# Two attention-normalisation scratch sets, and the post step of the layer tail split into an early and a late half

## The chip, the cores and the metric

One Trainium2 chip, all 8 cores, one launch. Each core works on 1,024 prompt frames (plus a halo of the frames before) and on two of the sixteen sample streams; the cores don't talk to each other. The metric is the device time in microseconds of the slowest core.

## The reference, cut to what matters

Two layers, each closed by `x <- LayerNorm(alpha * x + mixer(x))`, width 2048:

```
s = einsum(q, k) * scale            # 32 heads, 8 KV heads, window of 3 chunks of 64
p = exp(s - m) / (sum(exp(s - m)) + exp(sink - m))
y = (einsum(p, v) * silu(g)) @ attn_w_out
x1 = layer_norm(alpha * x + y, post_ln_g[0], post_ln_b[0])

u, g = glu(x1 @ conv_w_in)
c = layer_norm(causal_depthwise_conv_31(u) + b_dw)
y = (silu(c) * silu(g)) @ conv_w_out
out = layer_norm(alpha * x1 + y, post_ln_g[1], post_ln_b[1])
```

## The kernel before, in words

The program is written instruction by instruction for five in-order engines through a small scheduler, `Sched`. `op` (L88) and `dma` (L103) take lists of tokens (`Tk`) that are read and written, put a `wait_ge` in front of the instruction on its own engine for each producer or reader that has to be done (`_deps`, L56), and then issue it. Nothing is reordered: each engine's queue has the order in which the Python code emits. A DMA's waits stand in the queue of the engine that issues it (SP or POOL).

Six stages with barriers between them:
- Projection (L277 to L420): x is loaded, transposed to B1, multiplied by ten 512-column blocks of w_in; q goes to B2, k to KT, v to V, silu(g) to SG.
- Attention (L423 to L570): 76 items (19 query chunks of 64 or 16 frames, 4 pairs of KV heads each). `emit_S(k+1)` is emitted ahead of `emit_PV(k)`. `emit_PV` (L526) runs eight matmuls into pO and pD (two buffers each, `bi = k % 2`), then on DVE Dsb = pD + esk (L544), rD = 1/Dsb (DVE reciprocal L549 for even k; ACT Ln and Exp, L551 and L553, for odd k), og = pO * rD (L555), and on POOL the product of og and SG into B1 (L558). Dsb, rD and og have one buffer each. POOL's queue begins the stage with DMA issues: three weight blocks WB, then ck16 and Vc (L445 to L451).
- Attention tail (L574 to L631): `layer_tail` with `postC`.
- Convolution in-projection (L741 to L791), depthwise convolution as matmuls with diagonals (L817 on), channel LayerNorm.
- Last tail (L917 on): `layer_tail` with `postE`, tiles as before but shifted by 64 rows, the ninth with 62 rows.

`layer_tail` (L640) goes over nine tiles of 128 rows. For tile i it emits, in this order: `xload` of the residual rows into x32[bi] (SP, 1 MB, two buffers); four groups of 16 matmuls (TensorE) into pC[0..3], each followed by the DVE instruction z32 = alpha*x32 + pC (scalar_tensor_tensor, "STT", L653); statistics (DVE, L662 and L665), square root (ACT, L667), reciprocal and normalise (DVE, L669 and L670), times lnG and plus lnB (POOL, L673 and L675), all on z32[bi]; and then the *pending* post of tile i-1. The post of the last tile follows the loop.

`postC` (L602) is: store z32 to the scratch x1s in HBM (SP), cast z32 to bf16 in x1b (ACT, L604, one buffer), 16 transposes of x1b (TensorE, L609), and a copy to B2 (DVE, L615). `postE` (L960) is only the store of z32 to the output (SP). In the trace the tensors of the attention tail are x, z, pC and W; those of the last tail x32e, z32e, pCe and W4e.

So SP's queue has load 1, load 2, store 1, load 3, store 2, and so on, where each store waits for POOL's L675 of its tile.

Of the kernel before, what the change touches and what calls it, by code (L numbers as in the profile page):

```python
# [5 lines left out]
F32 = mybir.dt.float32  # L6
BF = mybir.dt.bfloat16
# [135 lines left out]
def build_nc():  # L143
# [44 lines left out]
    def sb(name, shape, dt, stack=None):  # L188
        return (stack or es_all).enter_context(nc.sbuf_tensor(name, list(shape), dt))
# [4 lines left out]
    with es_all:  # L194
# [58 lines left out]
        with ExitStack() as esAB:  # L253
# [168 lines left out]
            if DEBUG_PHASES >= 2:  # L422
                with ExitStack() as esB:  # L423
# [1 line left out]
                    P2 = [sb("P2_%d" % i, [128, 512], BF, esB) for i in range(2)]  # L425
                    tP1 = [Tk(), Tk()]
                    tP2 = [Tk(), Tk()]
                    Dsb = sb("Dsb", [128, 256], F32, esB)
                    rD = sb("rD", [128, 256], F32, esB)
                    og = sb("og", [128, 256], F32, esB)  # L430
                    tDsb, trD, tog = Tk(), Tk(), Tk()
                    ck16 = [sb("ck16_%d" % i, [128, 512], BF, esB) for i in range(2)]
                    tck = [Tk(), Tk()]
                    KTc = sb("KTc", [128, 4, 2, 128], BF, esB)
# [91 lines left out]
                    def emit_PV(k):  # L526
                        I = items[k]
                        bi = k % 2
                        nq, n4, pb, jj, qc0 = I["nq"], 4 * I["nq"], I["pb"], I["jj"], I["qc0"]

                        def mmPV(t):
                            for h in range(2):
                                hs = slice(h * 64, (h + 1) * 64)
                                cs = slice(jj * 128 + h * 64, jj * 128 + (h + 1) * 64)
                                p1 = P1[bi][:, h * n4:(h + 1) * n4]
                                p2 = P2[bi][:, h * n4:(h + 1) * n4]
                                t.matmul(pO[bi][hs, 0:n4], lhsT=I["V1"](cs), rhs=p1, start=True, stop=False)  # L537
                                t.matmul(pO[bi][hs, 0:n4], lhsT=I["V2"](cs), rhs=p2, start=False, stop=True)
                                t.matmul(pD[bi][hs, 0:n4], lhsT=onesb[:, 0:64], rhs=p1, start=True, stop=False)
                                ins = t.matmul(pD[bi][hs, 0:n4], lhsT=onesb[:, 0:64], rhs=p2, start=False, stop=True)  # L540
                            return ins
                        S.op("pe", mmPV, R=I["rdeps"] + [tP1[bi], tP2[bi]], W=[tO[bi], tD[bi]])
                        esb = esk[:, jj * 4:(jj + 1) * 4].unsqueeze(2).broadcast_to([128, 4, nq])
                        S.op("dve", lambda v: v.tensor_tensor(  # L544
                            out=Dsb[:, 0:n4].rearrange("p (g q) -> p g q", g=4),
                            in0=pD[bi][:, 0:n4].rearrange("p (g q) -> p g q", g=4), in1=esb, op=OP.add),
                            R=[tD[bi], tC], W=[tDsb])
                        if k % 2 == 0:
                            S.op("dve", lambda v: v.reciprocal(out=rD[:, 0:n4], in_=Dsb[:, 0:n4]), R=[tDsb], W=[trD])  # L549
                        else:  # L550
                            S.op("act", lambda a: a.activation(out=rD[:, 0:n4], in_=Dsb[:, 0:n4], func=AF.Ln),  # L551
                                 R=[tDsb], W=[trD])
                            S.op("act", lambda a: a.activation(out=rD[:, 0:n4], in_=rD[:, 0:n4], func=AF.Exp,  # L553
                                                               scale=-1.0), W=[trD])
                        S.op("dve", lambda v: v.tensor_tensor(  # L555
                            out=og[:, 0:n4], in0=pO[bi][:, 0:n4], in1=rD[:, 0:n4], op=OP.mult),
                            R=[tO[bi], trD], W=[tog])
                        S.op("pool", lambda g: g.tensor_tensor(  # L558
                            out=B1[:, jj * 4:(jj + 1) * 4, 128 + qc0:128 + qc0 + nq],
                            in0=og[:, 0:n4].rearrange("p (g q) -> p g q", g=4),  # L560
                            in1=SG[:, jj * 4:(jj + 1) * 4, qc0:qc0 + nq], op=OP.mult),
                            R=[tog, tSG], W=[tB1[I["qtile"]]])
# [11 lines left out]
        if DEBUG_PHASES >= 3:  # L574
            with ExitStack() as esC:
                W4 = sb("W4", [128, 16, 512], BF, esC)
                S.dma("pool", W4[:], waout[:, 1536:2048].rearrange("(k p) n -> p k n", p=128), W=[tWB[3]])
                Wc = [WB[:, :, 0:512], WB[:, :, 512:1024], WB[:, :, 1024:1536], W4[:]]
                lnG = sb("lnG", [128, 2048], F32, esC)
                lnB = sb("lnB", [128, 2048], F32, esC)  # L580
                tLN = Tk()
                S.dma("sp", lnG[:], plgd[0], W=[tLN])
                S.dma("sp", lnB[:], plbd[0], W=[tLN])
                x32 = [sb("x32_%d" % i, [128, 2048], F32, esC) for i in range(2)]
                z32 = [sb("z32_%d" % i, [128, 2048], F32, esC) for i in range(2)]
                x1b = sb("x1b", [128, 2048], BF, esC)
                tx32 = [Tk(), Tk()]
                tz32 = [Tk(), Tk()]
                tx1b = Tk()
                stt = sb("stt", [128, 4, 6], F32, esC)  # L590
                mv = sb("mv", [128, 2], F32, esC)
                sd = sb("sd", [128, 1], F32, esC)
                rstd = sb("rstd", [128, 1], F32, esC)
                tst = Tk()
                pC = [ps("pC%d" % i, [128, 512], F32, esC) for i in range(4)]
                tpC = [Tk(True) for _ in range(4)]
                pT = ps("pTc", [128, 2048], BF, esC)
                tpT = Tk(True)
                def xloadC(i, dst, tk):
                    S.dma("sp", dst[:], xcat[i * 128:(i + 1) * 128, :], W=[tk])  # L600

                def postC(i, bi):  # L602
                    S.dma("sp", x1s[(i - 1) * 128:i * 128, :], z32[bi][:], R=[tz32[bi]], W=[tX1S[i]])
                    S.op("act", lambda a: a.activation(out=x1b[:], in_=z32[bi][:], func=AF.Copy),  # L604
                         R=[tz32[bi]], W=[tx1b])

                    def trx(t):
                        for kk in range(16):
                            ins = t.transpose(out=pT[:, kk * 128:(kk + 1) * 128], in_=x1b[:, kk * 128:(kk + 1) * 128],  # L609
                                              identity=identb[:])  # L610
                        return ins
                    S.op("pe", trx, R=[tx1b, tC], W=[tpT])
                    pv = pT[:].rearrange("p (k n) -> p k n", k=16)
                    if i < 9:
                        S.op("dve", lambda v: v.tensor_copy(out=B2[:, :, (i - 1) * 128:i * 128], in_=pv),  # L615
                             R=[tpT], W=[tX1T])
                    else:
                        def ev9(v):
                            v.tensor_copy(out=B2[:, :, 1024:1088], in_=pv[:, :, 0:64])
                            v.tensor_copy(out=B2[:, :, 1118:1134], in_=pv[:, :, 64:80])  # L620
                            return v.tensor_copy(out=B2[:, :, 1164:1180], in_=pv[:, :, 96:112])
                        S.op("dve", ev9, R=[tpT], W=[tX1T])
                for tk in tB2:
                    tX1T.r.extend(tk.r)
                    if tk.w is not None:
                        tX1T.r.append(tk.w)
                S.op("dve", lambda v: v.memset(B2[:, :, 1088:1184], 0.0), W=[tX1T])
                layer_tail(nc, S, tiles=[(i, i * 128, 128) for i in range(1, 10)], actT=B1,
                           tact=lambda i: [tB1[i]], Wc=Wc, tW=tWB, xload=xloadC, x32=x32, tx32=tx32,
                           z32=z32, tz32=tz32, pC=pC, tpC=tpC, lnG=lnG, lnB=lnB, tLN=tLN, stt=stt, mv=mv,  # L630
                           sd=sd, rstd=rstd, tst=tst, epst=epst, tC=tC, post=postC)  # L631
# [8 lines left out]
def layer_tail(nc, S, tiles, actT, tact, Wc, tW, xload, x32, tx32, z32, tz32, pC, tpC, lnG, lnB, tLN,  # L640
               stt, mv, sd, rstd, tst, epst, tC, post):
    pending = None
    for n_, (i, c0, m) in enumerate(tiles):
# [16 lines left out]
        def stats(v, bi=bi, m=m):  # L660
            for cg in range(4):
# [12 lines left out]
                                                          in1=lnG[0:m, :], op=OP.mult), R=[tLN], W=[tz32[bi]])  # L674
        S.op("pool", lambda g, bi=bi, m=m: g.tensor_tensor(out=z32[bi][0:m, :], in0=z32[bi][0:m, :],  # L675
                                                          in1=lnB[0:m, :], op=OP.add), R=[tLN], W=[tz32[bi]])
        if prev_pending is not None:
            prev_pending()
        pending = (lambda i=i, bi=bi: post(i, bi))
    if pending is not None:  # L680
        pending()

# [4 lines left out]
def phase_D(nc, S, sb, ps, L):  # L687
# [24 lines left out]
    with ExitStack() as esD:  # L712
# [204 lines left out]
        with ExitStack() as esE:  # L917
# [39 lines left out]
                    S.dma("sp", dst[0:16, :], x1s[1088:1104, :], W=[tk])  # L957
                    S.dma("sp", dst[46:62, :], x1s[1120:1136, :], W=[tk])

            def postE(m, bi):  # L960
                if m < 8:
                    S.dma("sp", y_p[128 * m:128 * (m + 1), :], z32[bi][:], R=[tz32[bi]], is_output=True)
                else:
# [135 lines left out]
```

How the kernel before makes its waits and increments, by code:

```python
    def _wait(self, e, tok):  # L46
        if tok is None:
            return
        sem, val = tok
        key = id(sem)
        if e["waited"].get(key, 0) >= val:
            return
        e["h"].wait_ge(sem, val)
        e["waited"][key] = val
# [33 lines left out]
    def op(self, en, fn, R=(), W=()):  # L88
        self.nops += 1
        if self.nops > self.limit:
            return None
        e = self.eng[en]
        W = list(W) + [t for t in R if t.excl]
        R = [t for t in R if not t.excl]
        self._deps(e, R, W)
        ins = fn(e["h"])
        e["cnt"] += 1
        ins.then_inc(e["sem"], 1)
        tok = (e["sem"], e["cnt"])
        self._commit(tok, R, W)
        return tok
# [1 line left out]
    def dma(self, en, out, in_, R=(), W=(), is_output=False):  # L103
        self.nops += 1
        if self.nops > self.limit:
            return None
        e = self.eng[en]
        self._deps(e, R, W)
        slot = e["dsems"][e["dnext"] % len(e["dsems"])]
        e["dnext"] += 1
        if slot[1] > 0:
            self._wait(e, (slot[0], slot[1]))
        e["h"].dma_start(out=out, in_=in_).then_inc(slot[0], 16)
        slot[1] += 16
        tok = (slot[0], slot[1])
        self._commit(tok, R, W)
        if is_output:
            self.out_tokens.append(tok)
        return tok
```

## Time and profile before

| | us |
|---|---|
| three runs | 1829.33, 1868.88, 1898.81 |
| median | 1868.88 |
| profiled execution, own time | 1832.0 |
| its span (slowest core, core 5) | 1831.0 |
| spans of all cores | 1784.9 to 1831.0 |
| TensorE busy | 1421.5 (78%) |
| POOL, DVE, ACT busy | 519.4, 481.6, 466.3 |
| attention | 476 to 676 |
| attention tail | 676 to 912 |
| last tail (from the first pCe matmul) | 1687 to 1831 |

Times below are microseconds from the start of the span of core 5. "Busy" is a share of one engine's time; a wait is the idle time of an engine in front of an instruction, with the instruction that ended it. A DMA's landing time goes from its issue on the queue to the arrival of its last byte.

### The profile page before, as it was taken

To read this page: it belongs to the slowest core of one execution; us is meant where nothing else is said; L and a number is where in the kernel's file an instruction comes from. 1 tells how busy PE (TensorE), PEld (TensorE's weight loads), DVE (VectorE), ACT (ScalarE), POOL (GpSimd) and SP (SyncE) were. 2 spreads that over 40 slices of the span, in tenths; PEclk is the share of its full clock that TensorE was granted. 3 is DMA by queue.
4 is the path that set the end of the run, shared out by engine and by line. 5 is a ranking of instruction groups with operands and counts; after the bars stand their busy time and mean duration, and the time that the engine had idled before them with its cause. 6 is when DMAs were issued, how large, how long until landed. Compare 5 with 4: busy or idle time off the path is not lost.

```text
span 1831.0 us, 22259 instructions; the slowest of 8 cores (1784.9 to 1831.0 us)
## 1 busy us (share of the span) xinstructions
PE 1421.5 (78%) x8108; PEld 709.6 (39%) x8108; DVE 481.6 (26%) x1046; ACT 466.3 (25%) x677; POOL 519.4 (28%) x770
## 2 busy tenths in 40 slices
PE   0389999999466665777479999999789999503995
PEld 0344444455233332333235555555434444201442
DVE  0122222000066643333200000000112222483443
ACT  0111111111266640000124444444412222131000
POOL 1011111000122222333400000000188887052466
PEclk9999778999755557888779999999989999756998
DMA  9705332430660024333195555550090000005332
GB/s 144 117 3 68 54 51 43 71 52 1 85 85 1 1 40 123 115 93 92 55 143 73 69 70 70 64 61 15 9 131 1 1 1 1 1 0 107 134 139 104
DMA packets 80324, 113.75 MB, mean 62 GB/s; under 512 B 3069, under 2 KB 73469, under 8 KB 75101
## 3 DMA queue, kind: packets, MB, share of 16 engines
q0 software_dynamic: 72192, 68.68, 28.8%
q1 hardware_dynamic: 8023, 43.64, 7.5%
q8 instruction: 66, 1.08, 0.2%
q14 instruction: 43, 0.35, 0.1%
HBM read 161.74 MB, written 20.40 MB: 99 GB/s over the span
## 4 chain that ended last, share of the span: by engine, by line
PE 72%; DVE 10%; DMA 9%; POOL 3%; issue 3%; ACT 3%; DVEq 0%; ACTq 0%; POOLq 0%; SPq 0%; another core or an unknown queue 0%
PE pc L834 13%; PE psA L341 12%; PE pa L765 7%; PE pC L649 7%; PE pg L765 7%; PE pb L765 7%; PE psA L411 7%; PE pCe L649 7%; DMA xb<-xcat 4%; DVE rD L549 3%; DMA W<-waout 2%; DMA WB<-waout 1%; DVE Dsb L544 1%; DVE stt L662 1%; DMA WB<-cwin 1%
## 5 line engine op out<-in xcount | busy, mean ns | idle before, releaser
L834 PE MATMUL pc<-U,diag 128*128 128x512 bf16 (+1 forms) x1488 | 237.1, 322 | 17.9 <-POOL diag L822 17.9
L341 PE MATMUL psA<-WB,B 128*128 128x512 bf16 x896 | 227.3, 422 | 2.4 <-issue 2.4
L822 POOL TENSOR_SCALAR diag<-identb,wdws 128x128 bf16<-128x128 bf16 x496 | 186.6, 396 | 44.0 <-PE pc L834 43.9
L834 PEld LDWEIGHTS pc<-U,diag 128*128 128x128 bf16 x1488 | 117.4, 97 | 137.7 <-issue 20.3
L341 PEld LDWEIGHTS psA<-WB,B 128*128 128x128 bf16 x896 | 94.6, 106 | 127.7 <-issue 89.5
L765 PE MATMUL pa<-B,WB 128*128 128x512 bf16 (+1 forms) x768 | 137.7, 333 | 3.2 <-DMA WB<-cwin 3.2
L765 PE MATMUL pg<-B,WB 128*128 128x512 bf16 (+1 forms) x768 | 135.6, 330 | 0.0
L765 PE MATMUL pb<-B,WB 128*128 128x512 bf16 (+1 forms) x768 | 135.6, 330 | 0.0
L411 PE MATMUL psA<-B,WB 128*128 128x512 bf16 (+1 forms) x768 | 125.0, 326 | 0.0
L771 DVE TENSOR_TENSOR U<-pa,sig 128x512 bf16<-128x512 f32 (+1 forms) x48 | 27.3, 568 | 355.1 <-ACT sig L769 355.1
L649 PE MATMUL pC<-WB,B 128*128 128x512 bf16 x432 | 109.0, 418 | 3.0 <-POOL B L558 3.0
L785 POOL CAST U<-stT 128x30 bf16<-128x30 f32 x16 | 3.3, 204 | 377.1 <-DVE U L771 377.1
L769 ACT ACT_TABLE_LOAD x48 | 61.6, 1283 | 190.0 <-PE pb L765 190.0
L649 PE MATMUL pCe<-WB,B 128*128 128x512 bf16 (+1 forms) x432 | 94.8, 379 | 0.0
L765 PEld LDWEIGHTS pa<-B,WB 128*128 128x128 bf16 x768 | 68.3, 98 | 65.3 <-issue 6.1
L765 PEld LDWEIGHTS pg<-B,WB 128*128 128x128 bf16 x768 | 67.9, 98 | 60.4
L765 PEld LDWEIGHTS pb<-B,WB 128*128 128x128 bf16 x768 | 67.9, 98 | 60.4
L411 PEld LDWEIGHTS psA<-B,WB 128*128 128x128 bf16 x768 | 64.5, 98 | 60.6
L537 PE MATMUL pO<-P,V 128*64 128x256 bf16 x136 | 29.3, 404 | 73.4 <-DVE og L555 36.3
L558 POOL TENSOR_TENSOR B<-og,SG 128x256 bf16<-128x256 f32 (+1 forms) x76 | 47.9, 631 | 126.1 <-DVE og L555 118.5
L944 PE MATMUL pU<-ident,utail 128*16 128x128 f32 (+1 forms) x48 | 9.0, 368 | 95.8 <-POOL B L912 80.3
L673 POOL TENSOR_TENSOR z<-z,lnG 128x2048 f32<-128x2048 f32 x9 | 40.5, 4504 | 145.7 <-DVE z L670 145.7
(131 smaller groups left out, 1667.1 us busy)
## 6 DMA issues: line engine op xcount, KB each, us to landing
WB<-cwin POOLq DMA_DIRECT2D x16, 1536.0 KB, 16.2
WB<-wina POOLq DMA_DIRECT2D x10, 2048.0 KB, 18.3
x<-xcat SPq DMA_DIRECT2D x9, 1024.0 KB, 9.2
x1s<-z SPq DMA_DIRECT2D x9, 1024.0 KB, 6.1
x32e<-x1s SPq DMA_DIRECT2D x8, 1024.0 KB, 7.2
y_p<-z32e SPq DMA_DIRECT2D x8, 1024.0 KB, 4.7
WB<-waout POOLq DMA_DIRECT2D x3, 2048.0 KB, 34.8
WB<-cwout POOLq DMA_DIRECT2D x3, 2048.0 KB, 30.2
```

What stands on the lines that cost most here:

```text
L341: ins = t.matmul(psA[pa][:], lhsT=B1[:, kk, i * 128:(i + 1) * 128], rhs=Wt[:, kk, :], start=(kk == 0), stop=(kk == 15))
L411: ins = t.matmul(psA[pa][:, 0:n], lhsT=Wt[:, kk, c * 128:(c + 1) * 128], rhs=B1[:, kk, c0:c0 + n], start=(kk == 0), stop=(kk == 15))
L537: t.matmul(pO[bi][hs, 0:n4], lhsT=I["V1"](cs), rhs=p1, start=True, stop=False)
L549: S.op("dve", lambda v: v.reciprocal(out=rD[:, 0:n4], in_=Dsb[:, 0:n4]), R=[tDsb], W=[trD])
L558: S.op("pool", lambda g: g.tensor_tensor(out=B1[:, jj * 4:(jj + 1) * 4, 128 + qc0:128 + qc0 + nq], in0=og[:, 0:n4].rearrange("p (g q) -> p ...
L649: ins = t.matmul(pC[cg][0:m, :], lhsT=actT[:, kk, c0:c0 + m], rhs=Wc[cg][:, kk, :], start=(kk == 0), stop=(kk == 15))
L673: S.op("pool", lambda g, bi=bi, m=m: g.tensor_tensor(out=z32[bi][0:m, :], in0=z32[bi][0:m, :], in1=lnG[0:m, :], op=OP.mult), R=[tLN], W=[t ...
L765: ins = t.matmul(pp[bi][:, 0:n], lhsT=Wt[:, kk, part * 128:(part + 1) * 128], rhs=B2[:, kk, c0:c0 + n], start=(kk == 0), stop=(kk == 15))
L769: S.op("act", lambda a, bi=bi, n=n: a.activation(out=sig32[bi][:, 0:n], in_=pb_[bi][:, 0:n], func=AF.Sigmoid), R=[tpb[bi]], W=[tsig[bi]])
L771: S.op("dve", lambda v, bi=bi, n=n, c0=c0, ct=ct: v.tensor_tensor(out=U16[:, ct, c0:c0 + n], in0=pa[bi][:, 0:n], in1=sig32[bi][:, 0:n], op ...
L822: ins = g.tensor_scalar(out=diag[d][:, tap, :], in0=identb[:], scalar1=wdw[:, ct, tap:tap + 1], scalar2=1.0, op0=OP.mult, op1=OP.mult)
L834: ins = t.matmul(pc[bi][:, 0:n], lhsT=diag[d][:, tap, :], rhs=U16[:, ct, o0 + tap - 30:o0 + tap - 30 + n], start=(tap == 0), stop=(tap == 30))
```

## The change

Attention: Dsb, rD and og become two buffers each, taken by `bi = k % 2`, each with its own tokens. `layer_tail` calls the post step twice: `post(i, bi, "early")` right after POOL's instructions of the same tile, and `post(i, bi, "late")` where the pending post was. `postC` puts the store to x1s and the ACT cast in the early half and the transposes with their copy in the late half, with two x1b buffers (`i % 2`). `postE` puts its store in the early half and nothing in the late one.

```diff
-                    Dsb = sb("Dsb", [128, 256], F32, esB)
-                    rD = sb("rD", [128, 256], F32, esB)
-                    og = sb("og", [128, 256], F32, esB)
-                    tDsb, trD, tog = Tk(), Tk(), Tk()
+                    Dsb2 = [sb("Dsb%d" % i, [128, 256], F32, esB) for i in range(2)]
+                    rD2 = [sb("rD%d" % i, [128, 256], F32, esB) for i in range(2)]
+                    og2 = [sb("og%d" % i, [128, 256], F32, esB) for i in range(2)]
+                    tDsb2, trD2, tog2 = [Tk(), Tk()], [Tk(), Tk()], [Tk(), Tk()]
...
+                        Dsb, rD, og = Dsb2[bi], rD2[bi], og2[bi]
+                        tDsb, trD, tog = tDsb2[bi], trD2[bi], tog2[bi]
...
-                x1b = sb("x1b", [128, 2048], BF, esC)
+                x1b = [sb("x1b%d" % i, [128, 2048], BF, esC) for i in range(2)]
...
-                def postC(i, bi):
-                    S.dma("sp", x1s[(i - 1) * 128:i * 128, :], z32[bi][:], R=[tz32[bi]], W=[tX1S[i]])
-                    S.op("act", lambda a: a.activation(out=x1b[:], in_=z32[bi][:], func=AF.Copy),
-                         R=[tz32[bi]], W=[tx1b])
+                def postC(i, bi, when):
+                    if when == "early":
+                        S.dma("sp", x1s[(i - 1) * 128:i * 128, :], z32[bi][:], R=[tz32[bi]], W=[tX1S[i]])
+                        S.op("act", lambda a: a.activation(out=x1b[i % 2][:], in_=z32[bi][:], func=AF.Copy),
+                             R=[tz32[bi]], W=[tx1b[i % 2]])
+                        return
...
-                    S.op("pe", trx, R=[tx1b, tC], W=[tpT])
+                    S.op("pe", trx, R=[tx1b[i % 2], tC], W=[tpT])
...
+        post(i, bi, "early")
         if prev_pending is not None:
             prev_pending()
-        pending = (lambda i=i, bi=bi: post(i, bi))
+        pending = (lambda i=i, bi=bi: post(i, bi, "late"))
...
-            def postE(m, bi):
+            def postE(m, bi, when):
+                if when == "late":
+                    return
                 if m < 8:
                     S.dma("sp", y_p[128 * m:128 * (m + 1), :], z32[bi][:], R=[tz32[bi]], is_output=True)
```

## Rows read from the trace of the kernel before

**Rows 1.** Page, chain that ended last, share of the span by engine.
```profile
PE 72%; DVE 10%; DMA 9%; POOL 3%; issue 3%; ACT 3%; DVEq 0%; ACTq 0%; POOLq 0%; SPq 0%; another core or an unknown queue 0%
```

**Rows 2.** Busy time by stage: stretch, length, busy us (instructions) per engine, granted clock, DMA.
```profile
712.00:905.00 193.00, 137.16 (x640) 65.74 (x638) 70.62 (x104) 18.43 (x18) 80.42 (x18) 0.85 0.28 82
1687.00:1813.00 126.00, 125.12 (x580) 57.23 (x577) 60.88 (x93) 3.66 (x9) 71.92 (x16) 1.00 0.36 129
```

**Rows 3.** Waits in 712:905, of PE and of SP: total us, times, longest.
```profile
PE pTc L609 <- ACT x1b L604: 49.4, 8, 6.2
SPq L53 <- POOL z L675: 191.9, 8, 44.8
```

**Rows 4.** Timeline of one tile of the attention tail: start, duration, engine, instruction [idle].
```profile
771.77 0.69 DVE L653 SCALAR_TENSOR_TENSOR z<-x,pC 128x512 f32<-128x512 f32 x1 [2.77 <-PE pC L649]
777.86 1.86 PE L609 MATMUL pTc<-identb,x1b 128*128 128x128 bf16 x16 [6.20 <-ACT x1b L604]
782.30 4.50 POOL L675 TENSOR_TENSOR z<-z,lnB 128x2048 f32<-128x2048 f32 x1
786.88 0.33 SPq L113 DMA_DIRECT2D x1s<-z  x1
787.36 0.33 SPq L113 DMA_DIRECT2D x<-xcat  x1
```

**Rows 5.** Attention: waits in 498:676, and two og multiplies in the timeline.
```profile
DVE og L555 <- POOL B L558: 18.1, 2, 18.0
...
501.98 0.42 DVE L555 TENSOR_TENSOR og<-pO,rD 128x256 f32<-128x256 f32 x1 [17.96 <-POOL B L558]
504.77 0.42 DVE L555 TENSOR_TENSOR og<-pO,rD 128x256 f32<-128x256 f32 x1 [0.17 <-DVE rD L549]
```

**Rows 6.** Timeline of the attention tail: last STT of tiles 2 and 9, a load.
```profile
725.90 0.69 DVE L653 SCALAR_TENSOR_TENSOR z<-x,pC 128x512 f32<-128x512 f32 x1 [2.77 <-PE pC L649]
728.97 0.33 SPq L113 DMA_DIRECT2D x<-xcat  x1
...
890.63 0.69 DVE L653 SCALAR_TENSOR_TENSOR z<-x,pC 128x512 f32<-128x512 f32 x1 [2.76 <-PE pC L649]
```

**Rows 7.** Landing times: issues in 712:905 and 1700:1811; core 0, tile x.
```profile
x<-xcat SPq DMA_DIRECT2D x7, 1024.0 KB, 9.0
...
x32e<-x1s SPq DMA_DIRECT2D x6, 1024.0 KB, 7.2
y_p<-z32e SPq DMA_DIRECT2D x7, 1024.0 KB, 4.7
...
DMA to landing us min/median/max: 6.8/6.8/16.9
```

**Rows 8.** Timeline of the last tail, DVE and SP.
```profile
1715.42 0.69 DVE L653 SCALAR_TENSOR_TENSOR z32e<-x32e,pCe 128x512 f32<-128x512 f32 x1 [2.77 <-PE pCe L649]
1718.54 0.32 SPq L113 DMA_DIRECT2D x32e<-x1s  x1
1726.80 0.69 DVE L653 SCALAR_TENSOR_TENSOR z32e<-x32e,pCe 128x512 f32<-128x512 f32 x1 [5.63 <-DMA x32e<-x1s]
1729.38 0.69 DVE L653 SCALAR_TENSOR_TENSOR z32e<-x32e,pCe 128x512 f32<-128x512 f32 x1 [0.17 <-DVE z32e L653]
1800.16 5.29 SPq L113 DMA_DIRECT2D x32e<-x1s  x2
1808.10 0.68 DVE L653 SCALAR_TENSOR_TENSOR z32e<-x32e,pCe 62x512 f32<-62x512 f32 x1 [4.06 <-DMA x32e<-x1s]
1812.23 0.68 DVE L653 SCALAR_TENSOR_TENSOR z32e<-x32e,pCe 62x512 f32<-62x512 f32 x1 [1.75 <-PE pCe L649]
```

**Rows 9.** Clock after a long and after a short idle: stretches, and PE's timeline.
```profile
705.44:712.00 6.56, 6.56 (x17) 2.32 (x18) 0.00 (x0) 0.00 (x0) 0.00 (x0) 0.55 0.01 2
740.00:748.30 8.30, 8.30 (x39) 3.59 (x37) 1.38 (x2) 0.00 (x0) 0.94 (x1) 1.00 0.76 249
...
705.44 6.53 PE L649 MATMUL pC<-W,B 128*128 128x512 bf16 x16 [16.64 <-DMA W<-waout]
```

More of the change, by code:

```diff
@@ L585, in build_nc @@
                 z32 = [sb("z32_%d" % i, [128, 2048], F32, esC) for i in range(2)]
-                x1b = sb("x1b", [128, 2048], BF, esC)
+                x1b = [sb("x1b%d" % i, [128, 2048], BF, esC) for i in range(2)]
                 tx32 = [Tk(), Tk()]
                 tz32 = [Tk(), Tk()]
-                tx1b = Tk()
+                tx1b = [Tk(), Tk()]
                 stt = sb("stt", [128, 4, 6], F32, esC)
@@ L600, in xloadC @@
                     S.dma("sp", dst[:], xcat[i * 128:(i + 1) * 128, :], W=[tk])
-                def postC(i, bi):
-                    S.dma("sp", x1s[(i - 1) * 128:i * 128, :], z32[bi][:], R=[tz32[bi]], W=[tX1S[i]])
-                    S.op("act", lambda a: a.activation(out=x1b[:], in_=z32[bi][:], func=AF.Copy),
-                         R=[tz32[bi]], W=[tx1b])
+                def postC(i, bi, when):
[4 more added lines that the diff above has]
+                        return
                     def trx(t):
                         for kk in range(16):
-                            ins = t.transpose(out=pT[:, kk * 128:(kk + 1) * 128], in_=x1b[:, kk * 128:(kk + 1) * 128],
-                                              identity=identb[:])
+                            ins = t.transpose(out=pT[:, kk * 128:(kk + 1) * 128],
+                                              in_=x1b[i % 2][:, kk * 128:(kk + 1) * 128], identity=identb[:])
                         return ins
-                    S.op("pe", trx, R=[tx1b, tC], W=[tpT])
+                    S.op("pe", trx, R=[tx1b[i % 2], tC], W=[tpT])
                     pv = pT[:].rearrange("p (k n) -> p k n", k=16)
```

## The prediction, made before the change was run

> **What bounds the kernel now.** I read the chain that ended last first: TensorE holds 72% of it [rows 1], so a change pays only where it shortens TensorE's chain, and costs as soon as it puts something longer beside it. Then the busy time of the two stages that call layer_tail [rows 2]: in the attention tail (pC) TensorE works 137.2 of 193 us, in the last tail (pCe) 125.1 of 126 us. So the first has gaps that an edit could close and the second has none: there it can only lose. The waits name the gaps of the first: the transposes of x1b wait eight times for ACT, 49.4 us, and on SP's queue eight waits for POOL's second multiply-add pass hold 191.9 us [rows 3]. That SP spends almost the whole stage in that wait is harmless today, because the load behind it is for two tiles later. One tile in order of time [rows 4] gives every step of the loop.
>
> **Part 1, attention scratch.** Two of the 76 og multiplies wait for POOL's reader of og, 18.1 us in all, and one wait is 18.0 us of it [rows 5]. It is a start-up wait: POOL is held by its own DMA issues, so its first multiply is late and item 1 can't write og. In steady state og never waits for POOL for long, and the rewrites of Dsb and rD are covered by the order of DVE itself: og of the item before has already waited for rD. So the double buffer buys one item at the start: item 1 runs during the wait, and item 2 takes item 1's place at 501.98. The og of item 2 starts now at 504.77, so 2.8 us go [rows 5]. Bounds: 0 (item 2's chain ends late in another way) and 5.6 us (two items). I take -2.8. What is late next is POOL's first multiply, as before.
>
> **Part 2, the transposes' stall in the attention tail.** Now x1b of tile i-1 stands on ACT behind the square root of tile i, and TensorE waits from the end of tile i's matmuls until that copy is done: 6.20 us before each transpose group [rows 4], 49.4 us over eight [rows 3]. With the copy issued early, x1b of tile i-1 is done 2 us after POOL ends, long before TensorE finishes tile i. That wait goes. The second x1b buffer is needed for nothing else. If TensorE stayed the bound, the period of a tile would fall from 23.53 us (725.90 to 890.63, seven tiles [rows 6]) to 17.3 us.
>
> **Part 3, what the early half does to SP's queue.** SP is in order: it issues nothing while its front instruction waits. Now the order is load 1, load 2, store 1, load 3, store 2: each load waits for POOL of the tile two back. After the change it is load 1, store 1, load 2, store 2, load 3: load n+1 stands behind the store of tile n, which waits for POOL of tile n. The prefetch is gone, and a closed loop appears: last scalar_tensor_tensor (STT) of tile n, statistics, root, normalise, two POOL passes, store issued, load issued, load landed, first STT of tile n+1. Its terms:
> - last STT to the issue of the next load: 771.77 to 787.36, 15.6 us, of which POOL's two passes of 4.5 are more than half [rows 4].
> - landing of the load, issued 0.5 us behind a store of the same size: 9.0 us in this core's attention tail, 7.2 us in its last tail, 6.8 us on core 0 [rows 7]. I take this core's own two numbers, since it is the slowest core.
> - four STTs back to back when the load is what they wait for: 1726.80 to 1729.38, 2.6 us from first to last [rows 8].
> Period: 15.6 + 9.0 + 2.6 = 27.2 us in the attention tail, 15.6 + 7.2 + 2.6 = 25.4 us in the last tail. TensorE's part of a tile in the first tail is 23.5 less the 6.2 of waiting, 17.3 us with 1.9 of transposes in it [rows 4, 6]; it lies beside that with some 9 us to spare, so it stops being the bound in both.
>
> Attention tail: the load after store 1 is issued at 728.97 [rows 6]; it will be tile 2's. It lands at 738.0, the last STT of tile 2 is at 740.6 instead of 725.90: +14.7. Seven more tiles at 27.2 instead of 23.53: +25.5. Together +40.1 us; the 49.4 us of part 2 are inside this (they were in the 23.53) and are swallowed. Behind the last tile the same chain follows in both kernels.
>
> Last tail: here the early half gives nothing back, as there are no transposes. The load behind the first store is issued at 1718.54; as tile 1's it lands at 1725.7, last STT 1728.3 instead of 1715.42: +12.9. The period now is (1812.23 - 1715.42)/7 = 13.8 us [rows 8]; six tiles at 25.4 add 69.4. The last tile has two small loads one after the other, 1800.16 to the first STT at 1808.10, so 15.6 + 7.9 + 2.6 = 26.1 and +12.3. Together +94.6 us.
>
> Sum on the profiled execution, whose own time is 1832.0 (span 1831.0): 1832.0 - 2.8 + 40.1 + 94.6 = 1963.9 us. The three runs shown lie at 1829 to 1899 with the median 1868.9, 37 us above the profiled one, and what spreads them will be there again, though less of the new kernel hangs on TensorE's clock. I add about a quarter of the 37 and name 1974.
> Ends of the terms: landing of 6.8 us in both tails gives +22.5 and +91.8 and, with 5.6 off in attention, 1941. Landing of 9.0 and 8.26 us (1718.54 to the STT at 1726.80 that waited for it [rows 8]) and nothing from attention gives 1832 + 40 + 102 = 1974; on top of either come up to 37 us of spread.
>
> A rule for the landing: rows 7 show 6.8 to 9.0 us for 1 MB that shares the engines with a store of 1 MB. The Trainium skill (DMA: Bandwidth & Descriptors, section on the anatomy of one DMA) fits about 2.0 us plus bytes over 436 GB/s on the GpSimd path. As an estimate by that page a lone load takes 4.4 us and the pair 6.8 us; core 0's row agrees with the pair, this core's rows are above it, and the sum by the pair would be 1944. The same page (Rules for kernel authors) wants a DMA issued early and waited for late, which is what part 3 gives up.
>
> **Rivals.**
> - *The transposes' gain wins* (faster). If the loads were not felt, the attention tail would lose its 49.4 us: 1832 - 2.8 - 49.4 = 1780. The place is SP's queue, the price is the load's landing. In the attention tail the point is a landing under 23.5 - 15.6 - 2.6 = 5.3 us; in the last tail 15.6 + 2.6 = 18.2 us is over 13.8 with a landing of zero. For the whole gain the loads must not stand behind the store at all. For it: the gap is real [rows 3]. Against: the order of SP's queue, and 6.8 us as the lowest landing [rows 7]. 4%.
> - *Fast landings*: without TensorE's pace the cores drift apart and a load takes the 4.7 us of a 1 MB output store [rows 7]. Then the period is 22.9 in both: +10.4 - 4.4 in the first tail, 10.4 + 54.5 + 12.3 in the last, 1912. For it: loads and stores of eight cores no longer coincide. Against: the store is still 0.5 us ahead. 8%.
> - *TensorE goes down to 1.2 GHz for whole tiles*, as it now idles some 9 us of 27. The first 16 matmuls after a long idle take 6.53 us at granted 0.55 [rows 9], so a tile would be 26.1; with 1.9 of transposes and 0.7 of the first STT 28.7 against 27.2, and 26.8 against 25.4: +22 us, 1986. Against: later in a tile, after a gap of 6.2 us, the granted clock is back at 1.00, the 2.4 GHz level [rows 9]. The Trainium skill (TensorE: Matmul & The Clock Gate, Why this matters for your kernels) lets a matmul burst run cold after a DMA wait of such a length; by it only the start of each tile would be, which is covered. 6%.
> - *Slow landings*: 10 us or more in both, since every core now has its load on the path: 1 us more on 8 loads and 2.8 on 7, 28 us, 1992 and up. For it: 9.0 here against 6.8 on core 0 [rows 7], so a core can be well above another. Against: as many bytes in more time. 8%.
>
> **How the numbers follow.** The forecast (both tails bound by their loads, at landings between 6.8 and 10 us) has 72%, the rivals 4, 8, 6 and 8, and 2% is left for a result within 2% of before (about what a measurement of this kernel can tell from no change), where both effects would be halved. All but the first and the last are slower by over 2%: slower 0.94, same 0.02, faster 0.04. Range: 1932 (a little under the lower end) to 2015 (the upper end plus the spread).
>
> **What would show it.** In the changed profile: no wait of the x1b transposes for ACT; instead the first STT of every tile but the first waits for the load, in both tails; the time from a store's issue to the next load's is 0.5 us, and the period of stores 25 to 27 us in both; the pCe stage grows from 126 to about 220 us while TensorE's busy time in it stays near 125; the granted clock there falls. The og wait in attention moves from item 1 to item 2. Wrong would be: stores 17 us apart, or loads issued ahead of the store.

## The result, and the profile after

The changed kernel is slower: 1943.4 us in the median of nine runs, before 1846.0 of ten; ratio 1.0567, 95% interval [1.0506, 1.0629]. The ratio is taken over the executions in which the cores of neither die were slowed at a lower granted clock, and the medians over all of them, so the ratio stands for about +104 us while the medians lie 97 apart. The forecast was 1974 (1932 to 2015), slower with 0.94.

The profiled execution of the changed kernel took 1961.9 us (span 1960.8, core 6). Two of its cores spent 498 and 499 us in the projection and six 446 to 450, where the kernel before has two at 476 and six at 446 to 453, so spans are not compared below but stages. A stage is cut at DMA issues on SP's queue: attention from the first nk_s store to the load of lnG, first tail from there to the load of st, last tail from the load of lnGe to the end. Range over the eight cores, and mean:

```
us                  projection    attention            first tail           convolution    last tail
before              446 to 476    197.3-200.1, 198.7   232.2-236.2, 234.6   742 to 751     163.3-168.4, 166.3
after               446 to 499    192.2-194.1, 193.1   254.6-256.2, 255.2   743 to 750     257.3-261.2, 259.0
after less before                         -5.6                 +20.6                              +92.7
forecast                                  -2.8                 +40.1                              +94.6
```

The three differences add to +107.7 us, which closes with the +104 to some 4 us. The code of the projection and the convolution is untouched.

The page's chain by engine answers to [rows 1]: TensorE holds 54% instead of 72%, DMA 14 instead of 9, POOL 10 instead of 3.

```profile
PE 54%; DMA 14%; DVE 14%; POOL 10%; issue 4%; ACT 3%; DVEq 0%; SPq 0%; ACTq 0%; POOLq 0%; another core or an unknown queue 0%
```

The waits of the first tail on core 6, in total us, times, longest, answer to [rows 3]:

```profile
DVE z L657 <- DMA x<-xcat: 128.4, 8, 17.1
ACT x1b L607 <- POOL z L679: 100.8, 9, 11.2
...
PE pTc L613 <- ACT x1b L607: 50.3, 9, 23.5
PE pC L653 <- DVE z L657: 33.6, 7, 5.2
```

Every tile but the first waits for its load, 8 times, 128.4 us. TensorE has a wait per tile that was not there before, for the multiply-add (STT) that frees its PSUM bank (33.6 us). And it still waits for the cast: 50.3 us, of which one wait of 23.5 stands before the transposes of the last tile and eight add up to 26.8 (49.4 before, also in eight). The last tail says the same of x32e (here the first tile's wait is counted too):

```profile
DVE z32e L657 <- DMA x32e<-x1s: 142.9, 9, 17.9
...
PE pCe L653 <- DVE z32e L657: 68.3, 7, 11.0
```

One tile of the first tail in order of time (core 6) answers to [rows 4]; read it from the last STT at 802.00:

```profile
792.30 0.33 SPq L113 DMA_DIRECT2D x<-xcat  x1
...
794.12 1.86 PE L613 MATMUL pTc<-identb,x1b 128*128 128x128 bf16 x16 [2.47 <-ACT x1b L607]
799.42 0.69 DVE L657 SCALAR_TENSOR_TENSOR z<-x,pC 128x512 f32<-128x512 f32 x1 [15.85 <-DMA x<-xcat]
...
800.25 12.55 PE L653 MATMUL pC<-WB,B 128*128 128x512 bf16 x48 [4.27 <-DVE z L657]
...
802.00 0.69 DVE L657 SCALAR_TENSOR_TENSOR z<-x,pC 128x512 f32<-128x512 f32 x1 [0.17 <-DVE z L657]
...
807.88 4.52 POOL L677 TENSOR_TENSOR z<-z,lnG 128x2048 f32<-128x2048 f32 x1 [16.13 <-DVE z L674]
...
812.54 4.51 POOL L679 TENSOR_TENSOR z<-z,lnB 128x2048 f32<-128x2048 f32 x1
...
817.19 0.33 SPq L113 DMA_DIRECT2D x1s<-z  x1
...
817.67 0.33 SPq L113 DMA_DIRECT2D x<-xcat  x1
```

Last STT 802.00 to the next load's issue 817.67 is 15.67 us (15.6 in the forecast). The load before, issued at 792.30, let the first STT go at 799.42, 7.1 us later, which is its landing of 6.8 and 0.3 more. First to last STT is 2.6. The sum is 25.4, and the stores stand at 791.82 and 817.19, 25.4 apart. The loop is the one that the forecast drew, with a shorter landing. The landing times themselves answer to [rows 7]. First the issues in the stretch 742:944 of core 6 (last number, median us to landing), then core 0's lines for tile x and tile x32e:

```profile
x1s<-z SPq DMA_DIRECT2D x8, 1024.0 KB, 4.8
x<-xcat SPq DMA_DIRECT2D x7, 1024.0 KB, 6.8
```

```profile
DMA to landing us min/median/max: 6.8/6.8/12.3
...
DMA to landing us min/median/max: 2.8/6.8/7.1
```

And the busy times of stretches of both tails (the granted clock is the third number from the end) answer to [rows 2]:

```profile
733.00:947.00 214.00, 130.05 (x610) 59.96 (x608) 65.05 (x96) 19.54 (x17) 79.96 (x18) 0.78 0.23 83
1722.00:1942.00 220.00, 139.40 (x581) 60.05 (x578) 60.27 (x92) 3.64 (x9) 72.03 (x16) 0.83 0.22 79
```

The stretch of the last tail went from 126 us to 220 with 139.4 us of TensorE in it instead of 125.1, at a granted clock of 0.83 instead of 1.00. The busy time did not stay near 125 as forecast: in the tile above, the granted clock is 0.50, the 1.2 GHz level, from 800.25 to 803.70, behind the wait of 4.27 us, and 1.00, the 2.4 GHz level, in the last group from 812.64. Beside a load-paced period that costs nothing, as the experiment without POOL's second pass shows.

In attention the og multiply still waits for POOL in the start, one item later (core 0; the kernel before waited 17.15 us at its second og, here at the third), which answers to [rows 5]:

```profile
453.17 0.42 DVE L557 TENSOR_TENSOR og<-pO,rD 128x256 f32<-128x256 f32 x1
...
455.05 0.42 DVE L557 TENSOR_TENSOR og<-pO,rD 128x256 f32<-128x256 f32 x1 [1.12 <-ACT rD L555]
...
469.52 0.42 DVE L557 TENSOR_TENSOR og<-pO,rD 128x256 f32<-128x256 f32 x1 [11.86 <-POOL B L560]
```

### The profile page after: what moved, and what is told of

Read it like the earlier page. It is cut to its first block, busy times and chain, and to the rows that moved or that the text cites. A ratio compares the mean times of both kernels' runs of the same rounds, so it can differ in the third digit from the quotient of the medians.

```text
span 1960.8 us, 22174 instructions; the slowest of 8 cores (1894.4 to 1960.8 us)
## 1 busy us (share of the span) xinstructions
PE 1458.6 (74%) x8108; PEld 714.7 (36%) x8108; DVE 480.8 (25%) x1046; ACT 466.2 (24%) x677; POOL 519.1 (26%) x770
## 4 chain that ended last, share of the span: by engine, by line
PE 54%; DMA 14%; DVE 14%; POOL 10%; issue 4%; ACT 3%; DVEq 0%; SPq 0%; ACTq 0%; POOLq 0%; another core or an unknown queue 0%
PE psA L341 12%; PE pc L839 12%; PE psA L411 7%; PE pa L770 7%; PE pg L770 7%; PE pb L770 7%; DMA xb<-xcat 4%; DVE rD L551 3%; DMA x32e<-x1s 3%; DMA x<-xcat 3%; POOL z L677 2%; POOL z32e L677 2%; POOL z L679 2%; POOL z32e L679 2%; DVE Dsb L546 1%
## 5 line engine op out<-in xcount | busy, mean ns | idle before, releaser
L341 PE MATMUL psA<-WB,B 128*128 128x512 bf16 x896 | 244.4, 445 | 2.4 <-issue 2.4
L653 PE MATMUL pCe<-WB,B 128*128 128x512 bf16 (+1 forms) x432 | 107.9, 416 | 68.3 <-DVE z32e L657 68.3
L341 PEld LDWEIGHTS psA<-WB,B 128*128 128x128 bf16 x896 | 98.6, 111 | 140.1 <-issue 137.5
L653 PE MATMUL pC<-WB,B 128*128 128x512 bf16 x432 | 111.4, 426 | 36.4 <-DVE z L657 33.6
L411 PE MATMUL psA<-B,WB 128*128 128x512 bf16 (+1 forms) x768 | 131.1, 337 | 0.0
L653 PEld LDWEIGHTS pCe<-WB,B 128*128 128x128 bf16 (+1 forms) x432 | 45.5, 107 | 130.2 <-issue 89.1
L677 POOL TENSOR_TENSOR z32e<-z32e,lnGe 128x2048 f32<-128x2048 f32 (+1 forms) x9 | 40.5, 4503 | 173.6 <-DVE z32e L674 173.6
L383 POOL CAST t<-t 128x512 bf16<-128x512 f32 x46 | 28.2, 613 | 204.6 <-DVE t L379 204.6
```

Of the source, the lines that this page charges most:

```text
L341: ins = t.matmul(psA[pa][:], lhsT=B1[:, kk, i * 128:(i + 1) * 128], rhs=Wt[:, kk, :], start=(kk == 0), stop=(kk == 15))
L383: S.op("pool", lambda g, b3=b3, q16=q16: g.tensor_copy(out=t16[q16][:], in_=t32[b3][:]), R=[tt32[b3]], W=[tt16[q16]])
L411: ins = t.matmul(psA[pa][:, 0:n], lhsT=Wt[:, kk, c * 128:(c + 1) * 128], rhs=B1[:, kk, c0:c0 + n], start=(kk == 0), stop=(kk == 15))
L653: ins = t.matmul(pC[cg][0:m, :], lhsT=actT[:, kk, c0:c0 + m], rhs=Wc[cg][:, kk, :], start=(kk == 0), stop=(kk == 15))
```

## The experiments

Stage lengths are means over the eight cores, cut as above; the ranges are given where they matter.

### Attention: which of the three buffers

```diff
-                    og = sb("og", [128, 256], F32, esB)
+                    og2 = [sb("og%d" % i, [128, 256], F32, esB) for i in range(2)]
...
+                        og, tog = og2[bi], tog2[bi]
```

> The kernel before with two og buffers, Dsb and rD still single. Stage lengths are read on every core (attention, from the first store of that stage to the load of lnG: 197.3 to 200.1 us before, 192.2 to 194.1 after). Theory: og is the only one of the three buffers on which anything waits, so nearly the whole gain of the full double buffer (5.6 us) is here: 193 to 195 us, with the second og multiply 1.9 us behind the first instead of 17.9. Rival: part of the gain comes from Dsb and rD; then this kernel keeps only the 2.8 us of the start-up item, 195.5 to 196.5 us, and the odd items keep their 2.01 us step instead of 1.94.

Measured: attention 193.1 us (191.3 to 194.3), the same as with all three.

```diff
-                    Dsb = sb("Dsb", [128, 256], F32, esB)
-                    rD = sb("rD", [128, 256], F32, esB)
+                    Dsb2 = [sb("Dsb%d" % i, [128, 256], F32, esB) for i in range(2)]
+                    rD2 = [sb("rD%d" % i, [128, 256], F32, esB) for i in range(2)]
```

> The kernel before with two Dsb and two rD buffers, og still single. Theory: nothing waits for these two, attention stays at 197 to 200 us and the second og multiply still waits some 18 us for POOL. Rival: the 0.07 us per odd item come from here; then the attention stage is 2 to 3 us shorter with the start-up wait unchanged.

Measured: 199.0 us (198.4 to 199.7), no gain. The waits of DVE on core 0 in the two kernels, og alone and then Dsb and rD alone:

```profile
DVE og L556 <- POOL B L559: 12.2, 2, 12.0
```

```profile
DVE og L556 <- POOL B L559: 17.8, 2, 17.6
```

So the second og buffer is the whole of the 5.6 us, and the 18.1 us of waits that it was read from give back less than a third. The start times of all 76 og on core 0, counted from the first, in the changed kernel and in the one before, show two parts. The fourth og starts 4.4 us earlier than before; 2.8 of this is the item that runs inside the wait, as forecast, and the rest is POOL's release, which came at 16.35 us after the first og instead of 17.91. That last part can't be counted to the change: in the kernel with og alone the release came at 16.54 us on core 0 and at 18.95 on core 2. From then on each odd item takes 1.94 us instead of 2.01 behind its even one, on 34 pairs 2.3 us. That step is 1.95 in the kernel with og alone too.

### The tails one at a time

The change with the last tail's store back in the late half:

```diff
             def postE(m, bi, when):
-                if when == "late":
+                if when == "early":
                     return
```

> The full change, but the store of the last tail stays where it was (late). Theory (loads held behind early stores, one loop per tail, each by itself): last tail back at 165 to 168 us (258 to 261 with the change), first tail as with the change, 254 to 256 us; whole kernel 92 us shorter than the changed one, about 1850. Rival (TensorE's clock or traffic carried from one stage to the other): the last tail stays above 175.

Measured: first tail 256.2 us (253.4 to 260.5), last tail 165.0 (163.2 to 166.9), whole kernel 1843 to 1847 us. The tails are independent of each other, and 94.0 of the change's microseconds hang on this one line, in a tail whose post step is only that store.

### What the early cast is worth beside late loads

```diff
                     if when == "early":
                         S.dma("sp", x1s[(i - 1) * 128:i * 128, :], z32[bi][:], R=[tz32[bi]], W=[tX1S[i]])
-                        S.op("act", lambda a: a.activation(out=x1b[i % 2][:], in_=z32[bi][:], func=AF.Copy),
-                             R=[tz32[bi]], W=[tx1b[i % 2]])
                         return
+                    S.op("act", lambda a: a.activation(out=x1b[i % 2][:], in_=z32[bi][:], func=AF.Copy),
+                         R=[tz32[bi]], W=[tx1b[i % 2]])
```

> The full change with the ACT cast of the first tail put back into the late half, the stores early in both tails. The transposes wait for the cast behind the square root again. Theory: in a period set by the load (25.3 us) TensorE has room: cast and transposes end 8 us behind the last multiply-add of a tile, 15.7 us of matmuls follow, 23.7 against 25.0 until the last multiply-add of the next, so the first tail stays at 254 to 258 us although the wait of some 6 us per tile is back: its removal is worth nothing here. Rival: the early cast had been worth part of its 49 us even beside the late loads; then this tail grows by 10 us or more, to 265 and above.

Measured: 260.3 us (257.5 to 264.5), between the two. Five cores are above the theory's 258 and none reaches the rival's 265. The margin of 1.3 us was worked with a landing and a clock that not all cores have: on core 5 a group of 16 matmuls took 4.38 us instead of 3.62 in this stage, and a load issued at 825.22 let the STT go at 834.27, 9.05 us later. The two cores with the longest tails, 263.2 and 264.5, are also those with the slowest landings (7.9 us in the median, 6.7 to 7.0 on the others), so a part of the 5 us may be landing. The early cast is worth at most 5 us of its 49 beside late loads, and 44 or more are swallowed (one execution of each kernel).

### What sets the period: POOL's second pass taken out of both kernels

```diff
-        S.op("pool", lambda g, bi=bi, m=m: g.tensor_tensor(out=z32[bi][0:m, :], in0=z32[bi][0:m, :],
-                                                          in1=lnB[0:m, :], op=OP.add), R=[tLN], W=[tz32[bi]])
```

> The full change without POOL's second pass (the addition of the LayerNorm bias is left out in both layers). Theory: POOL's pass of 4.65 us with its gap stands in the loop of the changed kernel, so every tile of both tails gets that much shorter: 9 x 4.65 = 42 us per tail, first tail 213, last tail 217, whole kernel 84 us shorter, about 1858. Rival (TensorE at its lower clock, or traffic, sets the period): the tails move by less than 15 us each.

Measured: first tail 212.7 (-42.5), last tail 217.9 (-41.1), whole kernel 1830.1. Core 0's queue shows the period, 20.6 us between stores instead of 25.4:

```profile
703.62 0.33 SPq L113 DMA_DIRECT2D x1s<-z  x1
704.10 0.33 SPq L113 DMA_DIRECT2D x<-xcat  x1
724.25 0.33 SPq L113 DMA_DIRECT2D x1s<-z  x1
724.73 0.33 SPq L113 DMA_DIRECT2D x<-xcat  x1
```

The whole kernel came out 28 us lower than the 1858 expected. That number was set against 1943, and here all eight cores were through the projection in 446 to 452 us, where the profile of the changed kernel has two cores at 498 and 499.

> The kernel before without POOL's second pass (the same addition is left out). Theory: POOL stands beside TensorE there, only the last tile's pass is on the path: 4.7 us per tail, first tail 229 to 231, last tail 159 to 163. Rival: the pass is on the path of each tile already before the change; then this kernel loses tens of microseconds as the changed one does.

Measured: first tail 230.7 (-3.9), last tail 162.1 (-4.2). The same instruction costs nine passes in the changed kernel and one in the kernel before. TensorE's clock as the cause of the period is out: an edit of POOL alone moved it one for one. Both kernels leave out the addition of the LayerNorm's bias, so they show times only.

### How much of the landing is the store ahead of the load

```diff
+        if n_ + 1 < len(tiles):
+            xload(tiles[n_ + 1][0], x32[1 - bi], tx32[1 - bi], [tz32[bi]])
         post(i, bi, "early")
```

(the load at the head of the loop goes; `xload` gets a list of tokens to read, so that the load still waits for POOL)

> The full change, but behind POOL's last pass of tile n SP issues the load of tile n+1 first and the store of tile n second; the load still waits for POOL. It measures how much of the load's 6.8 us is the store ahead of it. Theory (the two transfers share the engines, the first one goes faster): the first multiply-add follows the load's issue by 5 us instead of 7.1 and the load is issued 0.5 us earlier, so each tile is 2.6 us shorter: first and last tail 234 to 237 us. Rival (the landing is the transfer's own time whatever stands ahead): only the 0.5 us per tile, 251 and 255 us.

Measured: 250.5 and 252.9 us, 4.7 and 6.1 less: the rival's time. SP's queue on core 0, with the load first, then the landing of tile x (loads) and of x1s (its stores and the last tail's loads together), and last the stores to x1s alone (issues in 690:900, median at the end):

```profile
690.39 0.33 SPq L113 DMA_DIRECT2D x<-xcat  x1
690.77 0.42 SPq L113 DMA_DIRECT2D x1s<-z  x1
715.14 0.33 SPq L113 DMA_DIRECT2D x<-xcat  x1
```

```profile
DMA to landing us min/median/max: 6.4/6.7/14.1
...
DMA to landing us min/median/max: 2.7/6.8/8.9
```

```profile
x1s<-z SPq DMA_DIRECT2D x9, 1024.0 KB, 8.6
```

The load takes 6.7 us at the head of the pair as it does behind the store (6.8): it is not faster for being first by 0.4 us, and the gain is the 0.5 us of its issue and little else. The store is what the order moves: 4.8 us when it is first, 8.6 when it is second, and nothing waits for it. The rival's reason is not shown with its time: in a later experiment loads with no store right ahead of them land after 5.1 us on the same core, so 6.7 is not the transfer's own time but that of a load with a store 0.4 us away.

### The loads out of the way

The full change with each load one tile ahead:

```diff
     pending = None
+    xload(tiles[0][0], x32[0], tx32[0])
     for n_, (i, c0, m) in enumerate(tiles):
         bi = n_ % 2
-        xload(i, x32[bi], tx32[bi])
+        if n_ + 1 < len(tiles):
+            xload(tiles[n_ + 1][0], x32[1 - bi], tx32[1 - bi])
```

> The full change, but each tail issues the load of tile n+1 ahead of the matmuls of tile n, so that SP's order is load, load, store, load, store as before the change. Theory (the loss is only the place of the loads; the early cast is a real gain once they are out of the way): no first multiply-add waits for more than 2 us in the mean for its load, the last tail is back at 164 to 168 us, and in the first tail TensorE runs 13.8 us of matmuls and 1.9 of transposes per tile without a pause, so 235 - 8 x (23.5 - 15.7) = 173 us; whole kernel 1832 - 6 - 62 = 1764 us, ratio to before 0.96. Rival (the transposes' stall is replaced by another wait, such as the POOL passes of 9.2 us or the two z32 buffers): first tail above 190 us, whole kernel above 1780.

Measured: first tail 191.9 us, last tail 164.3, whole kernel 1755.6 us, where before has 1828.1 to 1841.2 on that chip (no interval for this pair). The last tail is back where it was or a little under (166.3 before), and the first gains 42.7 us instead of losing 20.6. But 191.9 is not 173: the rival is right that another wait remained. Core 0:

```profile
713.80 0.69 DVE L659 SCALAR_TENSOR_TENSOR z<-x,pC 128x512 f32<-128x512 f32 x1 [2.76 <-PE pC L655]
...
724.35 4.52 POOL L681 TENSOR_TENSOR z<-z,lnB 128x2048 f32<-128x2048 f32 x1
...
728.50 0.69 DVE L659 SCALAR_TENSOR_TENSOR z<-x,pC 128x512 f32<-128x512 f32 x1 [2.76 <-PE pC L655]
...
729.07 1.91 ACT L607 ACTIVATE x1b<-z 128x2048 bf16<-128x2048 f32 x1 [11.25 <-POOL z L681]
...
731.23 1.46 PE L613 MATMUL pTc<-identb,x1b 128*128 128x128 bf16 x16 [2.84 <-ACT x1b L607]
```

The cast of the tile whose last STT is at 713.80 starts at 729.07, when POOL is done, and its transposes run at 731.23. TensorE finished the matmuls of the next tile 2.8 us earlier. So a pair of tiles is paced at 34.1 us by STT, statistics, two POOL passes, cast, transposes and one tile of matmuls, 17.0 us each. The rest of the miss is arithmetic: seven periods of the first tail held the stall, not eight, so the sum with the measured period is 235 - 7 x (23.5 - 17.0) = 189.5 us, and 2.4 us stay without a cause.

With both stores late instead, only the cast early:

> The full change, but with both stores back in the late half: only the cast of the first tail is early. Theory: SP's order is again that of before, so this is the same as issuing the loads ahead: first tail 173 us, last tail 164 to 168, whole kernel about 1764. Rival (an early store is of use by itself, or a late one holds a z32 buffer): 5 us or more behind the kernel with the loads ahead.

Measured: first tail 194.4 (191.6 to 199.7, the two highest on the two cores whose projection took 476 us), last tail 165.1, whole kernel 1751.7 at the lowest. The other six cores have 191.6 to 193.9. An early store is of no use by itself.

With all stores on ACT's queue (`S.dma("act", ...)` in both post functions):

> The full change with all stores of both tails issued from ACT's queue instead of SP's. The stores stay early and wait for POOL there; SP's loads wait for nothing but a free x32 buffer. Theory (it is the place in SP's queue and not the early store that costs): first tail 190 to 194 us and last tail 163 to 168, as with the loads issued ahead. Rival (an early store costs by itself, or its wait on ACT now holds the square root of the next tile): either tail above 200 or 175 us.

Measured: first tail 193.8 (191.4 to 195.0), last tail 165.5 (163.3 to 167.5), 1758.1 us. The stores are as early as in the change and each waits for POOL as there, only in a queue without loads. In their tails 155 us lie between this kernel and the changed one, and nothing differs but the queue of the stores. The loads of the first tail, which no longer start right behind a store, land faster on most cores (issues in 690:830, core 0; the medians of the loads on the other cores are 5.2 to 7.1):

```profile
x1s<-z ACTq DMA_DIRECT2D x8, 1024.0 KB, 4.3
x<-xcat SPq DMA_DIRECT2D x6, 1024.0 KB, 5.1
```

### A version that beats both

```diff
+        if len(pending) == 2:
+            pending.pop(0)()
         post(i, bi, "early")
-        if prev_pending is not None:
-            prev_pending()
-        pending = (lambda i=i, bi=bi: post(i, bi, "late"))
-    if pending is not None:
-        pending()
+        pending.append(lambda i=i, bi=bi: post(i, bi, "late"))
+    for late in pending:
+        late()
```

(on top of the loads ahead)

> The kernel with the loads ahead, whose late half now comes two tiles behind instead of one (the cast of tile n waits for the transposes of tile n-2, which use the same x1b buffer). In the kernel with the loads ahead a pair of tiles takes 34.1 us, 17.0 each, since the transposes of tile n stand ahead of the matmuls of tile n+2 and their cast ends 17.3 us behind the last multiply-add of tile n, after 15.1 us of matmuls. Theory: with two tiles of distance that wait is gone, TensorE runs 13.8 + 1.4 to 1.9 us per tile, the first tail is 8 to 11 us shorter, 181 to 184 us, last tail unchanged, and the two transposes left over at the end cost 2 to 3 us of that: whole kernel 1745 to 1750 where the kernel with the loads ahead has 1752 to 1756. Rival (the z32 buffers or the loads take over): first tail stays at 190 or more.

Measured: 1732.5 to 1736.1 us in four runs, where before has 1800.2 to 1804.0 in seven on the same chip; ratio 0.9616, 95% interval [0.9600, 0.9632]. First tail 170.5 us (169.8 to 171.3), last tail 165.1. That is 21 us less than with the loads ahead where 8 to 11 were expected. TensorE's timeline of core 0:

```profile
709.91 10.31 PE L655 MATMUL pC<-WB,B 128*128 128x512 bf16 x47
720.06 3.62 PE L655 MATMUL pC<-W,B 128*128 128x512 bf16 x15
723.51 1.06 PE L613 MATMUL pTc<-identb,x1b 128*128 128x128 bf16 x16
724.40 10.52 PE L655 MATMUL pC<-WB,B 128*128 128x512 bf16 x47
```

The transposes are without a wait in front and take 1.06 us from first to last instead of 1.87, since TensorE hardly stops in this stretch (granted clock 1.00 from 682 to 797). A tile with transposes is 14.7 us on the average of the two shown (709.91 to 724.40, then 739.33) instead of 17.0. The last STT of the first and of the ninth tile on core 0, with the loads ahead and then with the late half two tiles behind, show where the 21 us lie:

```profile
678.30 0.69 DVE L659 SCALAR_TENSOR_TENSOR z<-x,pC 128x512 f32<-128x512 f32 x1 [11.35 <-PE pC L655]
...
816.05 0.69 DVE L659 SCALAR_TENSOR_TENSOR z<-x,pC 128x512 f32<-128x512 f32 x1 [2.76 <-PE pC L655]
```

```profile
681.45 0.69 DVE L659 SCALAR_TENSOR_TENSOR z<-x,pC 128x512 f32<-128x512 f32 x1 [10.40 <-PE pC L655]
...
797.32 0.69 DVE L659 SCALAR_TENSOR_TENSOR z<-x,pC 128x512 f32<-128x512 f32 x1 [2.76 <-PE pC L655]
```

Eight tile periods take 115.9 us instead of 137.8. That is 21.9 us, the whole gain: 17.2 us per tile become 14.5, and the first two tiles of the new kernel, which have no transposes yet, take 13.8 each. From the last STT to the load of st both kernels take 20.9 us, so the cost of 2 to 3 us that was expected there for the two transposes left over did not come. The forecast had counted 15.2 to 15.7 us per tile and this cost.

## Why the prediction was right, point by point

- **Part 3, the queue.** The mechanism was right, and so were two of the three terms: 15.6 us from the last STT to the next load (15.67 measured), 2.6 for four STTs (2.6). The kernel with stores on ACT shows the queue's order as the cause, the kernels without POOL's second pass show the loop.
- **The landing** is the term that was mis-sized: 9.0 us in the first tail and 7.2 in the last, measured 6.8 in both. 2.2 us on eight loads are 17.6 of the 19.5 us that the first tail's +40.1 is above the +20.6. I had taken the slowest core's row as a property of the core. It was one of the execution: where the tails are as before, core 3 of one chip had 9.1 us in the first tail of one kernel (Dsb and rD alone) and 6.7 in that of another (og alone), while in the changed kernel all eight cores lie at 6.7 to 6.8. The lower end, 6.8 in both tails, was given and gives +22.5 and +91.8; measured +20.6 and +92.7.
- **The last tail**: +94.6 forecast, +92.7 measured.
- **Part 2, swallowed gain.** Right by and large: at least 44 of 49 us (cast put back: +5). That no wait of the transposes for the cast would be left was wrong: TensorE waits 26.8 us in eight of them. They cost nothing there, since the matmuls behind them wait for an STT and not for the transposes ([4.27 <-DVE z L657] at 800.25). The ninth wait, 23.5 us, is the chain behind the last tile. And the 17.3 us period that part 2 named for a TensorE bound is what the kernel with the loads ahead has (17.0), but by another bound, POOL's passes and the cast.
- **Part 1** named the buffer (og) and the start-up item rightly, 2.8 us, and missed the 0.07 us in every odd item. That -5.6 lies exactly on the end given as "two items" is luck: one item ran inside the wait, and the other half came from the odd items and from when POOL was released.
- **The sum**: +131.9 forecast, +107.7 by stages; of the 24.2 the first tail is 19.5 (17.6 of it the landing), attention 2.8, the last tail 1.9. The 10 us for spread on top were not called for. The measured 1943.4 lies near the lower end of 1941 and in the lowest fifth of the range, whose upper part was held by landings that didn't come.
- **Rivals.** The transposes' gain did not win; it does once the loads are out of the way. TensorE at 1.2 GHz for whole tiles did not happen: on core 6 three groups of a tile took 12.55 us for 48 matmuls at a granted clock of 0.83, and only the start of them ran at 0.50. The slow landings did not come, fast ones of 4.7 us neither.

## What to carry to other kernels

When a step is moved earlier, list what stands behind it in its queue: a store that waits for the end of a tile's chain turns every prefetch behind it into a load on the path, and the price is the chain plus the landing less the old period, here 11.6 us per tile in a stage that had no idle time. Give loads a queue without waits, or issue them ahead of the store by one tile. And after a stall is removed, ask how far the delayed consumer has to stand back: one tile gave 17.0 us per tile, two gave 14.7, the engine's own work.

## What the runs showed of the hardware

- A 1 MB load and a 1 MB store issued 0.4 to 0.5 us apart on SP, the load on the path: the load lands after 6.6 to 6.8 us in either order, the store after 4.8 when it goes first and after 8.6 when it goes second. The Trainium skill (DMA: Bandwidth & Descriptors, anatomy of one DMA) fits one DMA on the GpSimd path, and by that fit 2 MB together are, as an estimate, 6.8 us. The trace agrees for the load behind the store (6.8) and not for the pair in the other order, whose store lands 9.0 us after the load's issue.
- The same pair in the first tail of the kernel before, which is paced by TensorE, lands its load after 6.8 to 9.2 us depending on the core (medians over the tile x), and in the changed kernel after 6.7 to 6.8 on all. The pace alone is not the difference: with the cast put back, also paced by its loads, two cores have 7.9. The cause stays open.
- A multiply of DVE whose result buffer has no pending reader on POOL starts 0.07 us earlier behind ACT's result (steps of 1.94 instead of 2.01 us). That it is the wait itself was argued from the code, not tried alone.
- Sixteen transposes cost TensorE 1.06 us in a stream without pauses (granted clock 1.00), 1.46 behind a wait of 2.84 us (0.67) and 1.86 behind waits of 2.47 and 6.20 us (0.51 and 0.50). So what their place costs depends on the granted clock as well as on the wait in front of them.
